# A norm's squares summed by ones products between K tiles of a matmul block, in a fused two-model kernel

**Profiler page.** The page is one execution under the profiler, slowest core; times in us unless marked ns, Lnnn a source line. Parts: engine busy times, 40 slices in busy tenths (PEclk is TensorE's granted clock), DMA queues, the critical chain, the costliest instruction groups (busy, mean ns, idle before and its releaser), DMA issues.

```text
span 2135.3 us, 24366 instructions
## 1 busy us (share of the span) xinstructions
PE 2060.6 (97%) x9451; PEld 1612.8 (76%) x9451; DVE 1089.7 (51%) x1426; ACT 713.1 (33%) x1001; POOL 31.8 (1%) x61
## 2 busy tenths in 40 slices
PE   7999989999999999989999999899999979999998
PEld 5984467888888777767888888666668857888887
DVE  4334655542556444555543555765644566543544
ACT  4223433221224344433222234345442333222222
POOL 0000000000000000000000001000100000000000
PEclk9997799999999999999999999999999989999999
DMA  3320023324224322132334325211422313333322
GB/s 124 106 93 20 0 60 98 94 82 120 79 76 125 111 83 80 45 94 79 93 91 112 98 74 138 79 42 58 94 60 80 108 48 99 93 89 94 99 74 84
DMA packets 297846, 180.14 MB, mean 84 GB/s; under 512 B 22168, under 2 KB 294657, under 8 KB 297769
## 3 DMA queue, kind: packets, MB, share of 16 engines
q1 hardware_dynamic: 297752, 179.08, 29.4%
q10 hardware_dynamic: 16, 0.02, 0.0%
HBM read 176.85 MB, written 2.20 MB: 84 GB/s over the span
## 4 chain that ended last, share of the span: by engine, by line
PE 90%; DVE 5%; ACT 3%; issue 1%; SPq 0%; DMA 0%; ACTq 0%; DVEq 0%
PE psum L1337 26%; PE psum L1339 26%; PE psum L1338 26%; PE psum L1498 2%; PE psum L1671 1%; PE psum L1649 1%; DVE wl L871 1%; PE psum L1451 1%; PE psum L1529 1%; PE psum L1460 1%; PE psum L1676 1%; PE psum L1473 1%; PE psum L1506 1%; PE psum L1511 1%; ACT wh L559 1%
## 5 line engine op out<-in xcount | busy, mean ns | idle before, releaser
L871 DVE TENSOR_TENSOR wl<-stage,wh 128x2048 fp32r<-128x2048 f32 (+3 forms) x178 | 369.4, 2076 | 149.6 <-ACT wh L559 149.0
L559 ACT CAST wh<-stage 128x2048 fp32r<-128x2048 f32 (+3 forms) x178 | 306.2, 1721 | 229.9 <-PE psum L1339 223.5
L1337 PE MATMUL psum<-xl,wh 128*128 128x512 f32 x864 | 351.6, 407 | 10.5 <-DVE xl L886 9.6
L1339 PE MATMUL psum<-xh,wh 128*128 128x512 f32 x864 | 338.6, 392 | 0.0
L1338 PE MATMUL psum<-xh,wl 128*128 128x512 f32 x864 | 338.2, 391 | 0.0
L1337 PE MATMUL psum<-x2l,wh 128*128 128x512 f32 x768 | 303.6, 395 | 7.3 <-DVE wl L871 7.3
L1339 PE MATMUL psum<-x2h,wh 128*128 128x512 f32 x768 | 300.0, 391 | 0.0
L1338 PE MATMUL psum<-x2h,wl 128*128 128x512 f32 x768 | 299.9, 391 | 0.0
L1337 PEld LDWEIGHTS psum<-xl,wh 128*128 128x128 f32 x864 | 163.5, 189 | 70.8 <-issue 31.9
L1337 PE MATMUL psum<-hidl,wh 128*128 128x512 f32 x528 | 205.8, 390 | 2.6 <-DVE wl L871 2.6
L1339 PE MATMUL psum<-hidh,wh 128*128 128x512 f32 x528 | 205.4, 389 | 0.0
(11 more groups left out here) (255 smaller groups left out, 2517.3 us busy)
## 6 DMA issues: line engine op xcount, KB each, us to landing
stage<-in_ffn_w_gate_dram SPq DMA_DIRECT2D x44, 512.0 KB, 4.0
stage<-in_ffn_w_up_dram SPq DMA_DIRECT2D x44, 512.0 KB, 5.2
stage<-in_w_in_dram SPq DMA_DIRECT2D x40, 512.0 KB, 4.2
stage<-in_a_w_in_dram SPq DMA_DIRECT2D x24, 512.0 KB, 4.6
stage<-in_ffn_w_down_dram SPq DMA_DIRECT2D x32, 384.0 KB, 3.9
stage<-in_w_gate_dram SPq DMA_DIRECT2D x22, 512.0 KB, 4.0
stage<-in_w_up_dram SPq DMA_DIRECT2D x22, 512.0 KB, 5.2
stage<-in_ffn_w_down_dram SPq DMA_DIRECT2D x32, 320.0 KB, 3.8
```

The lines of the kernel that those rows point to most:

```text
L559: nc.scalar.copy(wh[:, par, 0:n], stage[:, par, 0:n]).then_inc(w_hi, 1)
L871: vec.tensor_tensor(wl[:, par, 0:n], stage[:, par, 0:n], wh[:, par, 0:n].bitcast(F32), ALU.subtract).then_inc(w_lo, 1)
L1337: mm(out, a_hi, b_lo, start=start, stop=False)
L1339: return mm(out, a_hi, b_hi, start=False, stop=stop)
```

**Old kernel.**

- median of 3 runs: 2134.98 us (2134.53 to 2137.72)
- the profiled execution: 2137.02 us, its span 2135.3 us
- TensorE (PE) busy: 2060.6 us, 97%
- VectorE, ScalarE, GpSimd busy: 1089.7, 713.1, 31.8 us
- share of PE in the chain that ended last: 90%
- mean granted TensorE clock: 0.978 of full
- one fp32r product at full clock, start to start: 0.227 us
- Square of one tile, ScalarE (line 854): 0.61 us
- addition of one square, VectorE (line 880): 0.685 us
- memset of `ss`, VectorE (line 1075): 0.485 us
- iota of the distance table, GpSimd (line 540): 0.881 us, at 1257.6 us
- first use of the distance table, VectorE (line 1116): at 1347.4 us

**Reference program.**

```python
x = x + rmsnorm_2(merged @ w_out[l], post_mix_w[l])
h = rmsnorm_2(x, pre_ffn_w[l])
f = (jax.nn.silu(h @ w_gate[l]) * (h @ w_up[l])) @ w_down[l]
x = x + rmsnorm_2(f, post_ffn_w[l])
```

**Modification.** The squares of the `post_mix` tiles are made by ScalarE right after the high part of each tile, and each is multiplied by ones by TensorE, all eight into one PSUM bank, between the K tiles of the first block of `up20` (the last one after the block). VectorE no longer adds them, the sum over tiles in `ss` for this norm is gone with one memset of `ss`, and later events are numbered one lower. The iota that fills the distance table waits for the start of the second feed-forward's first stage (`up10`) instead of its last (`down11`).

```diff
-        EVENT = {"x": 0, ..., "C_out": 5, "post_mix": 6, "down21": 7}
+        EVENT = {"x": 0, ..., "C_out": 5, "down21": 6}
...
-            pool.wait_ge(mm_done, st["down11"].b0)
+            pool.wait_ge(mm_done, st["up10"].b0)
             nc.gpsimd.iota(absd[:, :], pattern=[[2, 896]], base=-768, channel_multiplier=-2,
...
             for t in range(DT):
                 act.wait_ge(sq_src, t + 1)
                 part_hi("post_mix", t, res[:, t:t + 1, :])
-            for t in range(DT):
-                act.wait_ge(ss_added, 8 * EVENT["post_mix"] + t - 3)
-                nc.scalar.activation(work[:, t % 4, :], res[:, t, :], ACT.Square).then_inc(tile_sq, 1)
+                if t >= 4:
+                    act.wait_ge(post_summed, t - 3)
+                nc.scalar.activation(work[:, t % 4, :], res[:, t, :], ACT.Square).then_inc(post_sq, 1)
             feed_forward(2)
...
-                if k != 4:
+                if k not in (4, 6):
                     vec.memset(ss[:, :], 0.0).then_inc(ss_zero, 1)
...
-            for t in range(DT):
-                add_square(6, t, t % 4)
             feed_forward(2)
...
                         if first and a == 0:
                             if k == between[0]:
                                 between[1]()
+                            if name == "up20" and k:
+                                add_post_square(k - 1)
                             pe.wait_ge(sem_, count + k + 1)
...
                 multiply(name, s.b0, 0, True, between)
-                if norm is not None:
+                if norm == 6:
+                    add_post_square(DT - 1)
+                elif norm is not None:
                     norm_total(norm)
                 multiply(name, s.b0 + 1, 1, False)
...
+            def add_post_square(t):
+
+                pe.wait_ge(post_sq, t + 1)
+                last = mm(psum[:, 4, :], ones[:, :], work[:, t % 4, :], start=(t == 0), stop=(t == DT - 1))
+                last.then_inc(norm_sum if t == DT - 1 else post_summed, 1)
...
-            pe.wait_ge(ss_added, 8 * 8)
+            pe.wait_ge(ss_added, 8 * 7)
```

More of the change, by code:

```diff
@@ L303, in build @@
             sem(n) for n in ("d_sq", "d_ss", "d_ln", "d_rs", "d_full", "absd_ready", "absd_scaled"))
+        post_sq, post_summed = sem("post_sq"), sem("post_summed")
         post_scaled, rt_done, rt_out, post_ready, tok_rs, ot_done, ot_out, stored = (
             sem(n) for n in ("post_scaled", "rt_done", "rt_out", "post_ready", "tok_rs", "ot_done", "ot_out", "stored"))
-        EVENT = {"x": 0, "A_out": 1, "down01": 2, "B_outB": 3, "down11": 4, "C_out": 5, "post_mix": 6, "down21": 7}
+        EVENT = {"x": 0, "A_out": 1, "down01": 2, "B_outB": 3, "down11": 4, "C_out": 5, "down21": 6}
         SPLIT = {"x": (0, xh, xl, MIX0), "A_out": (1, x2h, x2l, FFN0), "down01": (2, xh, xl, KVN),
```

**Estimate beforehand.** TensorE was taken to bound the kernel, standing still around the change once, between the last feed-forward's first two blocks. The 3.6 us saved up to the third block, taken from 2134.98 us, gave 2131.4 us, range 2129.8 to 2133.4.

**Effect.** Change in run time: -0.16%.

| | before | after |
|---|---|---|
| median of 22 executions each | 2137.64 us (2134.53 to 2140.18) | 2134.32 us (2130.05 to 2136.02) |
| ratio | | 0.9984 (0.9978 to 0.9991) |
| span of the profiled execution | 2135.3 us | 2130.8 us |
| first block's first product to third block's first product | 35.28 us | 31.87 us |

By the ratio the change saves 3.4 us (1.9 to 4.7) of 2137.6. The three earlier executions of the kernel before, whose median is 2134.98 us, are the first three of its 22, and the two lowest of the 22 are among them.

A forecast was written before the change was run, and what follows sets the result against it.

The forecast's parts named there:

- The time: Whole kernel: predicted to take 2131.4 us, range 2129.8 to 2133.4.
- The size of the change: Whole kernel: 3.6 us saved, just short of 0.2%; chances faster 0.34, same 0.63, slower 0.03.
- The sum of squares ready 3.0 us earlier: Last feed-forward's first block: ones products between K tiles complete the sum near 1763.7 us instead of 1766.7.
- The cap at the third block: Third block's `wl` ends at 1775.4 us, against a start near 1779.0 before: 3.6 us saved, about 0.7 us spent waiting.
- The iota worth nothing: GpSimd's 0.88 us iota is needed hundreds of microseconds later, so moving it gains nothing.
- The slow ending: Rival: ones products keep TensorE at low clock through the first block, 34 us instead of 20; kernel ends near 2145.

**Why the prediction had the mechanism right and the time wrong.**

**The cause.** The kernel became 3.4 us faster (ratio 0.9984, 0.9978 to 0.9991) because the norm's sum of squares is complete 3.06 us earlier: the root that reads it starts 20.02 us after the last feed-forward's first product instead of 23.08. The memset that is gone adds 0.35 us on the way from the root to the third block, and together they are the 3.41 us by which the third block starts sooner. Before, TensorE stood still for 4.7 us behind eight additions on VectorE. After, ScalarE squares each tile in its pauses, and TensorE sums the squares between K tiles. With this part alone changed, and the iota at its old place, the kernel measured 2133.12 us against 2138.03 (ratio 0.9976, 0.9965 to 0.9986), and the stretch from the first block's first product to the third block's took 31.61 us instead of 35.28.

**The time: wrong, by its starting level.** The prediction took 3.6 us from 2134.98 us, the median of three executions, and gave 2131.4 with a range up to 2133.4. The measured time was 2134.32. The failed step is the base of the sum: over 22 executions the unchanged kernel's median is 2137.64 us, 2.7 us above that of the first three. With the predicted 3.6 us taken from it, the sum is 2134.0. The range left only 2.0 us above the point, less than the 3.2 us between the three executions. Whether the three were low by chance or for another reason is open. The warning stood in the figures given: one of the three executions took 2137.72, and the profiled one 2137.02, the execution from whose rows the 3.6 us were worked out.

**The size of the change: right.** 3.6 us predicted, 3.4 measured, and 3.41 in the traces (35.28 to 31.87 us). The last 0.2 us are a small slip: the prediction set the end of the split of the third block's weights after the change against the start of that block before it, and the block starts 0.14 us after the split ends. The chance put on a move of under 0.2% (0.63) fits the 0.16% that came, though the interval, 0.09% to 0.22%, reaches over that bound.

**The sum of squares ready 3.0 us earlier: right.** It was replayed as one ones product at the low clock, then seven tiles of 1.36 us and seven ones products of 0.86 us. Measured: 3.06 us. The tiles took 2.23 us each, as replayed (2.22). That the total fits so well is partly luck: the clock rose during the first ones product, which cost about 1.5 us instead of 1.7, and the last one ended 1.02 us after its start, where 0.86 was counted. That TensorE pays every product is shown by issuing each twice: the third block then started 7.7 us later than in the changed kernel, counted from the first block's first product, and the kernel took 2140.78 us against 2138.03 for the kernel before, slower than before instead of faster.

**The cap at the third block: right, a little small.** The prediction said that the second block would start at once but the third would wait about 0.7 us for its weights, since root, the 3.35 us reciprocal, epilogue, cast and split hang on the sum. The second block did start without a wait, 19.42 us after the first block's first product, where the replay had 20.0. TensorE was so at the third block sooner than predicted, and waited 0.99 us there. From root to third block took 11.85 us instead of 12.20, so the removed memset, 0.48 us long, gave 0.35 us.

**The iota worth nothing: right.** With the iota's earlier start alone the kernel took 2138.82 us against 2138.03 (ratio 1.0004, 0.9995 to 1.0013). The traces before and after do differ by 1 us at the place to which it moved, the start of the second feed-forward, but the same difference shows without the move and is missing with it: TensorE worked 5.6 us at half clock there in one trace and 3.4 us in the other.

**The slow ending: did not come.** The fear was that the ones products would hold TensorE at the low clock through the first block. The clock rose while the first of them ran, at 1746.4 us, 3.9 us after the block's first product; before, it rose 4.6 us after it, at 1748.3. With the squares changed alone it rose after 3.4 us, and with each ones product issued twice after 5.5 us; in none of these traces did it stay low.

**What was left out.** The prediction counted TensorE's restart at the low clock after the 4.7 us stall at the price of one trace. With TensorE kept busy during the stall by products whose result is thrown away, the third block started only 0.4 us sooner than in the trace of before. But in the trace of another run with the same code at this place the restart cost 1.6 us more (36.9 us from first to third block instead of 35.28). So the change also takes away a cost that varies from run to run; how much of the mean gain that makes is open, because 0.4 to 2.1 us of the clock's share is read from single traces.

**What to carry to other kernels.**

Count a change from a common event in both traces, and forecast the time from a base as wide as its executions, not from the median of three. When partial sums keep the matmul engine waiting, move them to it between K tiles only if the pauses and the removed wait exceed the products: here eight products at 0.86 us or more replaced a 4.7 us stall, a ones product of 1.74 us at the low clock, and 2.0 us of pauses. After taking a wait away, follow the chain that hangs on the result to the next buffer: it set the gain here, not the first block.

**What the runs showed of the hardware.**

Around TensorE's waits of 4.6 and 4.7 us the granted clock falls to half (1.2 GHz instead of 2.4), but in these traces neither the fall nor the rise stands at a fixed distance from the wait. At the start of the second feed-forward, after the same idle time of 4.6 us, the clock fell at 946.2 us in the trace of before, while TensorE still waited, and rose at 953.0, 5.6 us after the stage's first product. In that of after it fell only at 947.7, 0.5 us into the new work, and rose at 951.1, 3.9 us after the first product: a difference of 1.0 us in the stage. The stall of the last feed-forward, 4.7 us, passed at full clock in both traces of that code; the clock fell 0.4 and 0.5 us into the ones product behind it, which ran at half clock for the most part. This line of the windows view of the kernel before holds the stall and the ones product, at a mean clock of 0.87:

```profile
1760.30:1767.20 6.90, 1.74 (x3) 0.30 (x3) 6.18 (x7) 4.03 (x6) 0.00 (x0) 0.87 0.00 0
```

The low stretch then ended 1.6 us after the second block's first product in one trace and 5.1 us after it in the other. The Trainium skill, "TensorE: Matmul & The Clock Gate", in "What's actually happening", says that the number of cold matmuls varies between runs of one kernel; these traces agree, with about 4 products of the second block at the low clock in one and 12 in the other. Traces can so differ by 1 to 2 us in a stage that was not touched, which is as much as half of this change's gain.

A float32 ones product of 512 columns is recorded as two passes (x2). At full clock two such products in a row start 0.85 us apart, 0.43 us for each pass, where an fp32r product starts each 0.227 us. At the low clock fp32r products start 0.427 us apart. The Trainium skill, same page, in "Wait — 56ns, not 53.3ns?", gives 426.7 ns cold and 215.7 ns warm for 512 columns; the figure at the low clock agrees, and at full clock the measured 227 ns, with a weight load for each product, decides here.
